# Waits reordered, one copy moved to ScalarE, narrower pooling chunks and a split last block in a two-layer hybrid decoder kernel

### What does this kernel compute?

```python
def hybrid_layer(h, ...):
    proj = rms_norm(h, norm_g) @ w_in              # 2048 -> 42 blocks of 128 columns
    qa, fa, ia, ga, qb, kb, vb, gb, uc, gc = split(proj)
    ya = rms_norm(hgrn2_mixer(qa, fa, ia, lb, valid), hgrn_norm_g)   # 4 heads, gated linear recurrence
    qh = rope(rms_norm(qb, q_norm_g), pos)         # 16 heads of 64
    kh = rope(rms_norm(kb, k_norm_g), pos)         # 2 key heads
    yb = swa_sink_attention(qh, kh, vb, sinks)     # window 128, the 16 meta keys always visible
    yc = multiscale_pool(uc, valid, pool_w, pool_scale)   # windows 2, 4, 8, 16
    mixed = concatenate([ya * silu(ga), yb * silu(gb), yc * silu(gc)])
    return h + mixed @ w_out                       # 16 blocks of 128 columns
# two layers; the output is h[:, 128:], the 512 real tokens
```

### What does the change do?

- Tick constants: the first norm of layer 1 (RMS_AT) goes from tick 27 to 22. In layer 0 the transposes of the values (V_AT) go from 56 to 57, their low halves from one tick behind them to five, and the take-out of chunk 2 from 58 to 59. The low halves of the keys (K_LOW_AT) go in layer 0 from ticks 106 and 138 to 116 and 142.
- The reciprocals of the first of two turns are applied at ticks 9, 11, 13, 15 of chunk 23 in place of 4, 8, 10, 14; the second turn, in chunk 25, stays.
- The query product of the recurrence goes from tick 1 to tick 10 of the chunk behind its query chunk.
- In the last layer the four pooling-input chunks ("u") are computed from column 12, 12, 8 and 0 on, with halves of 258, 258, 260 and 264 columns.
- The meta probabilities' high halves are written by ScalarE behind its own exponentials, in place of a GpSimd copy; GpSimd still does the subtraction.
- The last block computes its first 256 real tokens through all 16 ticks, then the other 256, with a take-out and a store for each half.

```diff
@@ -43,6 +43,7 @@
 GATES = [m for kind, m in IN_CHUNKS if kind == "gate"]
 TICKS = KC
 HI_TICKS = (2, 5, 8, 11)
+HQ_TICK = 10
 
 
 MINI = {1: ("rms", 0)}
@@ -62,11 +63,13 @@
     return n in MINI and MINI[n][0] in ("pool", "hnorm")
 
 
-RMS_AT = (3 * TICKS + 4, 1 * TICKS + 11)
+RMS_AT = (3 * TICKS + 4, 1 * TICKS + 6)
 ROPE_AT = ([3 * TICKS + 8 + 13 * r for r in range(9)], [TICKS * (2 + r) for r in range(9)])
 ROPE_MINI, ROPE_LAST = (5, 8), (13, 17)
-LATE_OUT = {0: 3 * TICKS + 6, 1: 3 * TICKS + 6, 2: 58, 3: 71, 4: 84, 5: 96}, {0: 1 * TICKS + 12}
-V_AT = (3 * TICKS + 8, 2 * TICKS + 1)
+LATE_OUT = {0: 3 * TICKS + 6, 1: 3 * TICKS + 6, 2: 59, 3: 71, 4: 84, 5: 96}, {0: 1 * TICKS + 12}
+V_AT = (3 * TICKS + 9, 2 * TICKS + 1)
+V_LOW_AT = (V_AT[0] + 5, V_AT[1] + 1)
+K_LOW_AT = ([116, 142], [TICKS * 6 + 10, TICKS * 8 + 10])
 
 
 def rope_at(layer, n, tick, after):
@@ -119,7 +122,7 @@
 ATT_Q0 = [0, len(ATT_B[0])]
 
 
-RECIP_LOAD_SLOTS, RECIP_SLOTS, RECIP_TICKS = (22, 24), (23, 25), (4, 8, 10, 14)
+RECIP_LOAD_SLOTS, RECIP_SLOTS, RECIP_TICKS = (22, 24), (23, 25), ((9, 11, 13, 15), (4, 8, 10, 14))
 
 
 def recip_loads(layer, rounds):
@@ -179,6 +182,9 @@
 def span(layer, n):
 
     kind = CHUNKS[n][0]
+    if layer == DEPTH - 1 and kind == "u":
+        first = (N_META + 1 - WINDOWS[CHUNKS[n][1]]) // 4 * 4
+        return first, (T - first) // 2
     return (N_META, SEQ // 2) if layer == DEPTH - 1 and kind in ("q", "gate", "hq", "out") else (0, T // 2)
 
 
@@ -410,7 +416,13 @@
             c = n - N_IN
             N = NC * layer + n
             sp.wait_ge(s_z, N + 1)
-            if layer < DEPTH - 1:
+            if N == NTOT - 1:
+                for half in range(2):
+                    sp.wait_ge(s_z, NTOT + half)
+                    c = slice(N_META + half * SEQ // 2, N_META + (half + 1) * SEQ // 2)
+                    sp.dma_start(outT[KC - 1, :, c.start - N_META:c.stop - N_META], z[:, N % 2, PAD + c.start:PAD + c.stop])\
+                      .then_inc(s_sto[N % 2], 16)
+            elif layer < DEPTH - 1:
                 sp.dma_start(h1T[c], zs(N % 2)).then_inc(s_sto[N % 2], 16)
             else:
                 sp.dma_start(outT[c], z[:, N % 2, PAD + N_META:PAD + T]).then_inc(s_sto[N % 2], 16)
@@ -517,7 +529,7 @@
                     store(sp, layer - 1, NC - 1)
             store(sp, DEPTH - 1, NC - 1)
             for par in range(2):
-                sp.wait_ge(s_sto[par], 16 * (KC // 2) * DEPTH)
+                sp.wait_ge(s_sto[par], 16 * ((KC // 2) * DEPTH + par))
 
 
         @block.gpsimd
@@ -535,10 +547,6 @@
                 nq = N_META if ATT_B[layer][q][0] == 0 else P
                 heads = slice(2 * pair, 2 * pair + 2)
                 src = pr[0:nq, Q % 2, heads, AT_META:AT_CUR]
-                if Q >= 2:
-                    pool.wait_ge(s_amt, Q - 1)
-                pool.wait_ge(s_aex, 4 * Q + 2 * pair + 2)
-                pool.tensor_copy(pmc[0:nq, Q % 2, 0, heads], src).then_inc(s_apc, 1)
                 pool.wait_ge(s_apc, 2 * Q + pair + 1)
                 pool.tensor_tensor(pmc[0:nq, Q % 2, 1, heads], src, pmc[0:nq, Q % 2, 0, heads].bitcast(F32),
                                    ALU.subtract).then_inc(s_apm, 1)
@@ -793,6 +801,13 @@
                         act.activation(pr[0:nq, Q % 2, i, band(b)], pr[0:nq, Q % 2, i, band(b)], ACT.Exp, scale=-1.0,
                                        bias=st_neg[0:nq, Q % 4, i:i + 1],
                                        accum_out=st_den[0:nq, Q % 4, i:i + 1]).then_inc(s_aex, 1)
+                        if i % 2:
+                            heads = slice(i - 1, i + 1)
+                            if Q >= 2:
+                                act.wait_ge(s_amt, Q - 1)
+                            act.wait_ge(s_aex, 4 * Q + i + 1)
+                            act.activation(pmc[0:nq, Q % 2, 0, heads], pr[0:nq, Q % 2, heads, AT_META:AT_CUR], ACT.Copy)\
+                               .then_inc(s_apc, 1)
                         if i == 3:
                             act.wait_ge(s_aneg, Q + 1)
                             act.activation(st_es[0:nq, Q % 4], st_es[0:nq, Q % 4], ACT.Exp).then_inc(s_aes, 1)
@@ -1073,6 +1088,21 @@
                         ins = pe.matmul(o, st[:, state], hp[:, cols], start=False, stop=True)
                 ins.then_inc(s_ho, 1)
 
+            def last_block():
+
+                N = NTOT - 1
+                for half in range(2):
+                    c = slice(N_META + half * SEQ // 2, N_META + (half + 1) * SEQ // 2)
+                    for tick in range(TICKS):
+                        k = GATES[tick]
+                        if half == 0 and tick % 4 == 0:
+                            pe.wait_ge(s_wlo, lows_before(N, False) + tick // 4 + 1)
+                        passes = ((wh[:, N % 2, tick], mh), (wh[:, N % 2, tick], ml), (wl[:, N % 3, tick], mh))
+                        for i, (ws, xs) in enumerate(passes):
+                            ins = pe.matmul(G[:, N % 2, half, 0:SEQ // 2], ws, xs[:, k, c],
+                                            start=tick == 0 and i == 0, stop=tick == TICKS - 1 and i == 2)
+                    ins.then_inc(s_gemm, 1)
+
             for N in range(NTOT):
                 layer, n = divmod(N, NC)
                 g = G[:, N % 2]
@@ -1092,6 +1122,9 @@
                         pe.wait_ge(s_pevac, pool_no(pl, MINI[pn][1]) + 1)
                     else:
                         pe.wait_ge(s_ln, norm_no(pl, pn) + 1)
+                if N == NTOT - 1:
+                    last_block()
+                    continue
                 for tick in range(TICKS):
                     k = tick if n < N_IN else GATES[tick]
                     if tick % 4 == 0:
@@ -1276,6 +1309,8 @@
                     dve.wait_ge(s_sto[N % 2], 16 * (KC // 2) * layer)
                 if n == 0:
                     dve.wait_ge(s_rt, norm_no(layer, 1) + 1)
+                if N == 2:
+                    dve.wait_ge(s_avt, 1)
                 if N < 2:
                     dve.wait_ge(s_raw, N + 1)
                     signal(dve.tensor_tensor(zz, zz, rstd[:], ALU.mult), s_z)
@@ -1286,6 +1321,17 @@
                     if 4 * layer + idx:
                         dve.wait_ge(s_hvt, 4 * layer + idx)
                 signal(dve.tensor_tensor(halves(dst, c0, w), src, halves(rstd, c0, w), ALU.mult), s_z)
+
+            def take_out_last():
+
+                N = NTOT - 1
+                dve.wait_ge(s_res[(KC - 1) % 2], 16 * (KC // 2) * DEPTH)
+                dve.wait_ge(s_sto[N % 2], 16 * (KC // 2 * DEPTH - 1))
+                for half in range(2):
+                    c = slice(N_META + half * SEQ // 2, N_META + (half + 1) * SEQ // 2)
+                    dve.wait_ge(s_gemm, NTOT + half)
+                    signal(dve.tensor_tensor(zs(N % 2)[:, c], G[:, N % 2, half, 0:SEQ // 2], res[(KC - 1) % 2][:, c],
+                                             ALU.add), s_z)
 
             def rope_first(N):
 
@@ -1632,14 +1678,14 @@
                         rope_last(NC * layer + r + 1)
                     if tick == 2 and pkind == "gate":
                         gate_product(N - 1)
+                    if tick == HQ_TICK and pkind == "hq":
+                        pl, pn = divmod(N - 1, NC)
+                        dve.wait_ge(s_th, tanh_no(pl, pn) + 1)
+                        c0 = blocks_at(pl)
+                        both = [a[:, c0:].rearrange("p (g two) -> p two g", two=2) for a in (ta_, zs((N - 1) % 2))]
+                        signal(dve.scalar_tensor_tensor(hqs[0][:, 0:2, 0:(T - c0) // 2], both[0], 1.0, both[1],
+                                                        ALU.add, ALU.mult), s_hq)
                     if tick == 1:
-                        if pkind == "hq":
-                            pl, pn = divmod(N - 1, NC)
-                            dve.wait_ge(s_th, tanh_no(pl, pn) + 1)
-                            c0 = blocks_at(pl)
-                            both = [a[:, c0:].rearrange("p (g two) -> p two g", two=2) for a in (ta_, zs((N - 1) % 2))]
-                            signal(dve.scalar_tensor_tensor(hqs[0][:, 0:2, 0:(T - c0) // 2], both[0], 1.0, both[1],
-                                                            ALU.add, ALU.mult), s_hq)
                         if pkind == "out" and (N - 1) // NC < DEPTH - 1:
                             x_low((N - 1) // NC + 1, pidx, zs((N - 1) % 2))
                             x_sum((N - 1) // NC + 1, pidx)
@@ -1654,9 +1700,9 @@
                         rope_first(NC * layer + r + 1)
                     if slot_minis(n) and MINI[n][0] == "pool" and tick == mini_tick(n) + 1:
                         pool_out(N)
-                    if n in K_SPLIT_SLOTS and tick == K_SPLIT_TICK + 3:
-
-                        kv = K_SPLIT_SLOTS.index(n)
+                    if TICKS * n + tick in K_LOW_AT[layer]:
+
+                        kv = K_LOW_AT[layer].index(TICKS * n + tick)
                         rows = slice(64 * kv, 64 * kv + 64)
```

(9 more changed lines are left out.)

### What did one profiled run look like?

How to read it: one execution, slowest core, us unless ns; L and a number is a source line. 1 busy time by engine, 2 the same in 40 slices (tenths; PEclk the granted TensorE clock), 3 DMA queues, 4 the chain that set the end, 5 groups by cost and what they waited for, 6 DMA issues and landing times.

```text
span 1565.3 us, 26233 instructions
## 1 busy us (share of the span) xinstructions
PE 1543.3 (99%) x10408; PEld 1421.3 (91%) x10408; DVE 947.5 (61%) x1828; ACT 646.5 (41%) x1290; POOL 197.0 (13%) x348
## 2 busy tenths in 40 slices
PE   8999999999999999999999999999999999999999
PEld 8999899999999999999998889888999878888887
DVE  6787687677778445334345766776787774532221
ACT  6766566622332323232235665666232342321211
POOL 0111665400000000000000006543000000000000
PEclk9999999999999999999999999999999999999999
DMA  7222111124212223344342222112232122234442
GB/s 278 99 82 81 55 55 55 63 77 110 80 58 79 81 87 117 123 134 152 123 141 94 81 85 78 55 61 75 82 108 78 58 81 85 104 116 155 134 150 68
DMA packets 39018, 151.78 MB, mean 97 GB/s; under 512 B 5344, under 2 KB 14064, under 8 KB 23920
## 3 DMA queue, kind: packets, MB, share of 16 engines
q1 hardware_dynamic: 38464, 149.52, 28.6%
q10 hardware_dynamic: 432, 0.57, 0.1%
HBM read 141.22 MB, written 8.59 MB: 96 GB/s over the span
## 4 chain that ended last, share of the span: by engine, by line
PE 88%; DVE 6%; DMA 2%; issue 1%; ACT 1%; POOL 1%; SPq 1%; DVEq 0%; POOLq 0%; ACTq 0%
PE ps_gemm L1108 75%; PE ps_mix L1013 2%; PE ps_mix L932 2%; PE ps_mix L978 2%; PE ps_mix L946 1%; PE ps_gemm L893 1%; PE ps_gemm L880 1%; PE ps_mix L880 1%; DMA x_in<-in_xT 1%; DVE h_att L1524 1%; DVE h_qp L1487 1%; DVE w_lo L1180 1%; DMA a_rden<-rden 1%; PE ps_mix L974 1%; PE ps_mix L1056 0%
## 5 line engine op out<-in xcount | busy, mean ns | idle before, releaser
L1108 PE MATMUL ps_gemm<-x_hi,w_hi 128*128 128x264 f32 (+1 forms) x2176 | 542.7, 314 | 1.2 <-DVE z L1288 0.7
L1108 PE MATMUL ps_gemm<-x_hi,w_lo 128*128 128x264 f32 (+1 forms) x2176 | 528.5, 308 | 0.0
L1108 PE MATMUL ps_gemm<-x_lo,w_hi 128*128 128x264 f32 (+1 forms) x2176 | 527.6, 307 | 0.0
L1108 PEld LDWEIGHTS ps_gemm<-x_hi,w_hi 128*128 128x128 f32 x2176 | 353.7, 189 | 20.9 <-issue 0.9
L1108 PEld LDWEIGHTS ps_gemm<-x_hi,w_lo 128*128 128x128 f32 x2176 | 352.0, 188 | 19.5
L1108 PEld LDWEIGHTS ps_gemm<-x_lo,w_hi 128*128 128x128 f32 x2176 | 351.5, 188 | 16.9
L630 ACT ACTIVATE w_hi<-w_stage 128x512 fp32r<-128x512 f32 x464 | 266.7, 618 | 167.4 <-DVE z L1272 122.7
L1180 DVE TENSOR_TENSOR w_lo<-w_stage,w_hi 128x512 fp32r<-128x512 f32 x392 | 256.7, 689 | 73.7 <-ACT w_hi L630 67.6
L1108 PE MATMUL ps_gemm<-mixed_hi,w_lo 128*128 128x264 f32 (+1 forms) x768 | 205.3, 322 | 0.0
L1108 PE MATMUL ps_gemm<-mixed_lo,w_hi 128*128 128x264 f32 (+1 forms) x768 | 205.0, 321 | 0.0
L1108 PE MATMUL ps_gemm<-mixed_hi,w_hi 128*128 128x264 f32 (+1 forms) x768 | 203.8, 320 | 0.0
(11 more groups left out here) (187 smaller groups left out, 1581.5 us busy)
## 6 DMA issues: line engine op xcount, KB each, us to landing
w_stage<-in_w_in SPq DMA_DIRECT2D x82, 1024.0 KB, 4.9
w_stage<-in_w_out SPq DMA_DIRECT2D x32, 1024.0 KB, 5.4
res<-in_xT SPq DMA_DIRECT2D x16, 264.0 KB, 5.4
h1T<-z SPq DMA_DIRECT2D x16, 264.0 KB, 5.7
res<-h1T SPq DMA_DIRECT2D x16, 264.0 KB, 5.4
a_rden<-rden SPq DMA_DIRECT2D x32, 128.0 KB, 5.1
out<-z SPq DMA_DIRECT2D x16, 256.0 KB, 5.6
x_in<-in_xT SPq DMA_DIRECT2D x3, 1056.0 KB, 13.1
```

The source lines that it names most:

```text
L1108: ins = pe.matmul(g[:, bank, 0:size], ws, xs[:, k, c:c + size], start=tick == 0 and i == 0, stop=tick == TICKS - 1 and i == 2)
```

### How fast was the old version?

| what | value |
|---|---|
| median of 3 runs | 1567.38 us (1566.72 to 1567.76) |
| the profiled execution, its own time | 1567.18 us |
| the span of its profile | 1565.3 us |
| PE busy | 1543.3 us (99%), 10408 matmuls |
| PEld busy (weight load) | 1421.3 us (91%) |
| DVE busy | 947.5 us (61%) |
| ACT busy | 646.5 us (41%) |
| POOL busy | 197.0 us (13%) |
| mean granted TensorE clock | 0.999 |
| chain that ended last, PE's share | 88% |

### What did the forecast say?

TensorE was taken to bound the kernel. Gains of 5.1 (VectorE moves), 0.4 (meta probabilities), 0.6 (narrower u chunks) and 0.3 us (split last block) summed to 6.4 us, giving 1561.0 us, between 1558.3 and 1564.6.

### What happened to the run time?

New time over old: 0.998, so close to no change.

The changed kernel took 1564.24 us (median of 17 executions, 1562.41 to 1566.08) against 1567.38 us before; the ratio is 0.998 with a 95% interval of 0.9972 to 0.9987. It is 3.1 us faster, just 0.2%. The forecast was 1561.0 us (1558.3 to 1564.6) and 6.4 us of gain: the median lies in the range, the gain is half of the forecast. The profiled execution took 1566.04 us, its span is 1564.1 us.

What follows compares the result with a forecast made beforehand.

Steps and rivals of the forecast that it cites:

- I take 0.4 net of 72 more operations on ScalarE: Meta probabilities, both attention stages: of 2.9 us in two TensorE waits, 0.4 us gained; GpSimd's subtractions stay in front.
- waits that the moves on VectorE were to remove: TensorE's waits in layer 0, the recurrence and layer 1's start: together 6.0 us, of which 5.1 us taken.
- 3.9 us of waits stood in the rows: Profile's wait rows before, layer 0's rotary part: 3.3 us for squares' low halves, 0.6 us for value transposes.
- a wait removed comes back nearly one for one: Whole kernel: TensorE is busy 1543.3 of 1565.3 us, so nearly all of a removed wait shortens the time.
- The recurrence: Reciprocals and query product leave the ticks in front of the recurrence's square, worth its 1.4 us wait.
- The earlier norm of layer 1: Start of layer 1: the earlier norm frees z sooner, 0.7 us.
- The narrower u chunks: Last layer's pooling-input chunks: 16 columns saved over 96 matmuls, at 0.42 to 0.45 ns a column, 0.6 us.
- The split last block: Last block: 96 smaller matmuls for 48 cost 0.25 us; half the take-out and store remain; 0.3 us net gain.
- The other way that was named: Both attention stages: ScalarE's 72 copies delay values products 0.2 us in each of 36 batches, about 1568.5 us; slower: 0.03.

### Why the gain was half of the forecast

**The main cause.** Moving the copy of the meta probabilities' high halves from GpSimd to ScalarE was forecast to bring 0.4 us; it cost 2.4 to 2.7 us, because a VectorE subtraction at the start of layer 0's attention was then held for 3.23 us in place of 0.69 us. With the copy put back on GpSimd and the rest of the change kept, the kernel took 1561.55 in place of 1564.24 us; with that move alone on the kernel before it took 1569.65 in place of 1567.25 us. So the change without it gained 5.7 us of the 6.4 us forecast. That 1564.24 us still lies between 1558.3 and 1564.6 us owes to the width of that range. This is the step that failed: "I take 0.4 net of 72 more operations on ScalarE". It looked at the queue in front of the waiting product (GpSimd's) and at the engine that got the work (ScalarE), and put what the move does to VectorE at nothing without a reason. The gain that it counted on was real, and larger than 0.4 us. With the copy on ScalarE and the subtraction no longer held (GpSimd waiting for its own subtraction) the kernel took 1560.53 us, 1.0 us less than with the copy on GpSimd (1561.55 us). So the move gave about 1.0 us, and the held subtraction took away 3.7 us.

**The mechanism.** Before the change GpSimd's copy was followed by a wait for its own result, a pause of 0.08 us. Without it GpSimd's operations followed each other without a pause, and a VectorE subtraction with two inputs in SBUF took 3.23 us in place of 0.69 us. TensorE then waited 2.5 us where it had waited 1.4 us. Behind this it ran 3 us at 0.51 and the next 4 us at 0.94 of its clock, which cost another 1.7 us (3.00 x 0.49 + 4.00 x 0.06). A wait of GpSimd for its own subtraction, put into the changed kernel behind each of the 72 subtractions with nothing else altered, brought it from 1564.24 to 1560.53 us, and the held operation, the 2.5 us wait and the half clock were gone. The Trainium skill, "SBUF — State Buffer", section "Who interferes with whom", states that a VectorE instruction with two SBUF inputs contends with a GpSimd instruction that reads SBUF, and the other fully blocks. The traces agree (1.14 us for the first of the two subtractions beside one 1.06 us sum), and they show more than one operation's length: the second was held through four.

**What is shown and what is not.** That the pause matters is shown by adding it. That the half clock cost 1.7 us in the profiled execution follows from the rows of the granted clock; that the wait brings it on is only seen side by side: the three profiled kernels with the held operation had it, the three without it had not. Each was profiled in one execution only, and the half clock need not come in all of them. The profiled execution of the changed kernel took 1566.04 us, of which 1.94 us are its own slow start; without that and without the 1.7 us it would be 1562.4 us, an estimate. Five of the 17 executions took 1562.4 to 1562.9 us. So the held operation alone probably costs some 0.9 to 1.4 us against 1561.55 us, and the 2.7 us between the medians include the half clock of a part of the executions. How the port is handed over between back-to-back operations was not tried.

**The waits of TensorE.** Of 6.0 us of waits that the moves on VectorE were to remove, the forecast counted on 5.1 us. Laid side by side, the two traces give 1.74 us in the rotary part of layer 0 (chunks 2 to 10), 1.78 us in the recurrence (chunks 18 to 41) and 0.95 us in chunks 42 to 61. That is 4.5 us, so the sum was nearly right, its parts were not, and it is partly luck that they made up for each other. In the rotary part, 3.9 us of waits stood in the rows and 1.74 us came back; that a wait removed comes back nearly one for one did not hold here. The square's wait of 1.7 us in chunk 3 went (chunk 3 is 2.28 us shorter), but chunk 4 got 1.53 us longer: in VectorE's order the values' low halves now stand ahead of the keys' last rotary product, TensorE is earlier, and it waits 1.3 us for the next square. The keys' low halves gave 1.45 us back, and a wait later on grew by 0.5 us. What the traces suggest is a chain through VectorE, ScalarE and TensorE, one link for each rotary block, that keeps its own pace, so that a wait taken away ahead of it is partly waited again; no run tests that order by itself. With these moves undone the kernel took 1566.36 us, 2.1 us more.

**The recurrence** gave 1.78 us where 1.4 were counted: 0.80 us in chunk 20 and 1.69 us in chunk 23, less 0.72 us in chunk 24, where TensorE has a new wait of 0.5 us (for h_qp). In the timeline the reciprocals now stand right ahead of the next head's preparation; that they cause the wait is read from that order and not tested. Layer 1 had the same two effects, -0.71 and +0.69 us. **The earlier norm of layer 1** gave 0.95 us, counted 0.7.

**The columns and the end** came near to what was counted. The narrower u chunks gave 0.5 us. The forecast had 0.6 us, from a cost of 0.42 to 0.45 ns a column; its own rows give 0.45 (231 ns for 512 columns) and 0.46 (121 ns for 264), and with those 0.7 us. The split last block took 0.24 us more (0.25), and the stretch behind the last matmul 0.56 us less, 0.32 us net (0.3).

**The other way that was named**, ScalarE's extra copies holding up the values' products in each of 36 batches, did not happen. With that move alone on the kernel before, TensorE's waits for the probabilities at the values' products were 2.0 us over both layers, as before. The whole change had 0.4 us there, and the same 0.4 us with the copy put back on GpSimd.

### What carries over to other kernels?

Where VectorE operations with two SBUF inputs run beside GpSimd, an operation taken off GpSimd can lengthen VectorE's, as it did here. Look in the timeline at what stands between GpSimd's operations, because a pause may be what lets VectorE in. Before counting on a wait, follow who else runs in that stretch, and whether a chain behind it will wait for the same thing again one link later. And lay the two traces side by side chunk by chunk: the total of 3.1 us hid a loss of 2.4 us in seven chunks out of 116.

### What did the runs show of the hardware?

- A VectorE subtraction of 64x512 with both inputs in SBUF took 0.69 us in a pause of GpSimd, 1.14 us beside one GpSimd sum and 3.23 us beside four GpSimd operations that overlapped in the records by 0.03 to 0.04 us. One added wait of GpSimd on itself, a gap of 0.08 us, ended this and was worth 3.7 us.
- After 3 us with TensorE busy for 0.67 us, its clock was 0.51 in the next 3 us, and 0.94 in the 4 us behind: 1.7 us lost behind a wait of 2.5 us. Behind waits of 1.0 us (GpSimd pausing) and 1.4 us (the copy on GpSimd) at the same place it stayed at 1.00.
- The last store, of 128 KB, landed in 1.7 us, and the one of 256 KB before the change in 2.0 us: halving it saved 0.3 us.
